# A decoder layer with expert gathers on one core: a new order of statements from the last projections to slot 47

## The chip, the cores and the metric

The kernel runs on one core of a Trainium2 chip. The metric is the device time of one execution in microseconds (us), as the median of several runs. The core has a matmul engine (PE; its weight loads are listed as PEld), a vector engine (DVE), a scalar engine (ACT), GpSimd (POOL), which here also issues the indirect gathers, and SyncE (SP), which issues the plain loads and stores. Sixteen DMA engines carry all transfers of the core.

## What is computed

One layer over 512 tokens of width 1024, batch 1, all in float32:

```python
h = x
h = h + hybrid_mixer(rms_norm(h, norm_mix), w_in, conv_w, ..., w_out, rel_bias)
h = h + peer(rms_norm(h, norm_ffn), w_query, sub_keys1, sub_keys2, expert_down, expert_up)
return rms_norm(h, norm_final)
```

The mixer projects the normed input, sends eight heads through attention over a window of 128 keys with sinks and a position bias, and eight heads through a Mamba-2 scan in chunks of 128 (convolution, decays, a state that is carried from chunk to chunk, a gate `z`, a norm), joins both and projects with `w_out`. The channel mixer is a lookup of experts:

```python
q = (xn @ w_query).reshape(b, s, PEER_HEADS, 2, PEER_HALF)          # 8 heads, two halves of 128
v1, i1 = top_k(q[..., 0, :] @ sub_keys1.T, 16); v2, i2 = top_k(q[..., 1, :] @ sub_keys2.T, 16)
top_s, pos = top_k(v1[..., :, None] + v2[..., None, :], 16)          # 16 of 256 pairs
u = expert_down[idx]                                                 # gathered rows
act = gelu(einsum('bthkd,btd->bthk', u, xb)) * softmax(top_s)
out = einsum('bthk,bthkd->btd', act, expert_up[idx])
```

## The kernel before, in words

**Tiles and slots.** The 512 tokens are four tiles of 128, which are also the four chunks `c` of the mixer. A *query* `q` is one head of one tile (32 in all); each has 16 *slots*, so there are 512 slots `s`. For each slot POOL gathers, by index, one row per token with the down and the up vector side by side: 128 rows of 8 KB, 1.05 MB. There are ten row buffers; slot `s` uses buffer `s % 10`, so `gather(s)` (L364 to L391) waits until slot `s - 10` is done. The first ten buffers lie in memory that the mixer used, and each waits for the end of its last user: rows 1 and 2 for `z_ps` 4 (the fourth `project_z`), row 3 for `y_ps` and `off_read`, row 4 for `mixS_ready` 4, row 5 for all scores, row 6 for `pv_ps` 4 (the last `attend`), row 9 for both `turn_mix` of chunk 3. Row 0 waits for the first `routed`, which `search_indices(0)` gives.

**One slot.** DVE's `dots(s0, n)` (L961) multiplies the down half of a landed row with the token and sums; ACT's `group` (L557) takes gelu and, once DVE's `gates` (L970) has multiplied with the softmax, writes a diagonal matrix; PE's `expert` (L1361) adds diagonal times up half into PSUM, four matmuls, and counts `row_free`. Up to slot 47 every fourth slot (3, 7, 11, ...) is added by DVE instead (`add_row`, L952), which counts `row_added`.

**One query.** PE's `query` (L1334) multiplies the normed tile with 1 MB of weights, `keyed` (L1352) the result with the keys; ACT copies both out; DVE's `search_halves`, `search_sums` and `search_indices` (L908 to L950) find the 16 pairs and write the row numbers.

**Weights of the queries.** SP loads them in one list. Queries 2 and 3 follow on `z_ps` 4 (L300 to L302). Query 4 follows on four `wo_half` and on the end of slot 14 (L303 to L307), in two halves of 512 KB each, as its place in memory is spread in pieces of 128 floats. `wo_half` counts the halves of the output projection: chunk 0 is done in one go by `out_half`, chunks 1 to 3 in 48 single `pieces` of one 128-row block each (L1385), 16 to a chunk; the fourth `wo_half` comes with the 16th piece. Queries 5 to 7 follow on eight `wo_half`. `query(q)` waits for its weights on PE:

```python
sp.wait_ge(sem("wo_half"), 4)
sp.wait_ge(sem("row_free"), PE_DONE[TOPK - 1])
for j in range(2):
    sp.dma_start(w_head[4][:, :, j, :], ...).then_inc(sem("wq_in4"), 16)
...
pe.wait_ge(sem(f"wq_in{q}"), 32 if q == 4 else 16)
```

**What sets the order.** Each engine runs its own list of calls, written out by hand, strictly in order; semaphores join the engines. Between the last projections and slot 47 (about 80 to 345 us) these lists interleave the four chunks of the mixer, the first five queries and the first 48 slots. From slot 48 on a loop with a fixed pattern runs. A wait that isn't met holds up everything behind it on its engine.

Of the kernel before, what the change touches and what calls it, by code (L numbers as in the profile page):

```python
# [49 lines left out]
S_Q = NXB + 2  # L50
# [40 lines left out]
def layer(nc, x, x_t, w_in_blocks, w_vd, norm_mix, conv_w, conv_b, dt_bias, a_log, d_skip, ssd_norm_w, sinks, w_out,  # L91
          rel_bias, bucket_line, norm_ffn, w_query, keys1_t, keys2_t, experts_du, norm_final, out):
    line_dram = nc.dram_tensor("line_scratch", (P, HEADS * LW), F32, kind="Internal").ap()
    with ExitStack() as ctx:
# [230 lines left out]
        def _(gp):  # L325
# [68 lines left out]
            gate(0)  # L394
            state_decay(1)
            skip(1)
            add_off(1)
            skip(2)
            gate(1)
# [12 lines left out]
            gather(10)  # L412
            gather(4)
# [6 lines left out]
            gather(14)  # L420
            gather(15)
            gather(16)
            gather(17)
# [7 lines left out]
        def _(act):  # L431
# [147 lines left out]

            dt_exps()  # L580
            values()
            decay_exps()
            ssd_start(0)
            ssd_decay(0)
# [7 lines left out]
            ssd_start(1)  # L592
            mixed(0, 1)
            mixed(0, 0)
            ssd_decay(1)
            softmax(1, 0)
            softmax(1, 1)
            squared_half(0)
            squared_half(1)
            turned(1, 0)  # L600
            transposed(0, 0)
            ssd_start(2)
            transposed(0, 1)
            turned(1, 1)
            gates_z(1)
            turned(1, 2)
            ssd_decay(2)
            query(0)
            keyed(0)
            turned(1, 3)  # L610
            gates_z(2)
            ssd_start(3)
            softmax(2, 0)
            softmax(2, 1)
            turned(2, 0)
            turned(2, 1)
            mixed(1, 1)
            query(1)
            turned(2, 2)
            keyed(1)  # L620
            turned(2, 3)
            exp_gates(0)
            group(0, 1)
            ssd_decay(3)
            gates_z(3)
            mixed(1, 0)
            mixed(2, 1)
            softmax(3, 0)
            turned(3, 0)
            softmax(3, 1)  # L630
            turned(3, 1)
            turned(3, 2)
            turned(3, 3)
            query(2)
            group(1, 1)
            mixed(2, 0)
            mixed(3, 1)
            group(2, 2)
            mixed(3, 0)
            group(4, 4)  # L640
            keyed(2)
            group(8, 4)
            exp_gates(1)
# [6 lines left out]
            group(28, 4)  # L650
            keyed(3)
            group(32, 4)
            group(36, 4)
            group(40, 4)
            query(4)
            exp_gates(3)
            group(44, 4)
            keyed(4)
# [24 lines left out]
        def _(dve):  # L683
# [308 lines left out]
            projected(S_K, qkT[:, 0, :])  # L992
            time_steps()
            projected(S_Q, qkT[:, 1, :])
            projected(S_Q + 1, qkT[:, 2, :])
            projected(S_Q + 2, qkT[:, 3, :])
            to_chunk_end()
            projected(S_Q + 3, qkT[:, 4, :])
            scores(0, 0)
            ssd_inputs(0)  # L1000
            ssd_segments(0)
            scores(0, 1)
            maxima(0)
# [5 lines left out]
            attended(0)  # L1009
            ssd_inputs(1)  # L1010
            ssd_segments(1)
            ssd_masks(1)
            scores(1, 0)
            scores(1, 1)
            maxima(1)
            add_projection(0, 0)
            add_projection(0, 1)
            ssd_state(1)
            ssd_diagonal(1)
            norm_ffn_tile(0, early_w)  # L1020
            ssd_inputs(2)
            go(v.tensor_copy(iota16, iota16i[:]))
            ssd_segments(2)
            ssd_masks(2)
            z_product(1)
            ssd_state(2)
            search_halves(0)
# [41 lines left out]
            add_projection(1, 1)  # L1069
            search_sums(2)  # L1070
# [8 lines left out]
            search_halves(3)  # L1079
            dots(32, 4)  # L1080
            gates(32, 4)
            add_projection(2, 1)
# [3 lines left out]
            search_indices(3)  # L1086
            dots(40, 4)
            gates(40, 4)
            add_projection(3, 0)
            dots(44, 4)  # L1090
            gates(44, 4)
            search_halves(4)
# [504 lines left out]
```

## Time and profile before

| | |
|---|---|
| median of 3 runs | 1539.23 us (1537.77 to 1543.08) |
| the profiled execution | 1540.8 us, of it 1539.0 us span |
| busy: PE, DVE, POOL, ACT | 1326.4, 1072.2, 660.8, 379.4 us |
| bytes moved | 570.80 MB, of it 536.90 MB by the gathers |
| mean granted TensorE clock | 0.953 |

Times in the views count from the span's start. A busy time tells how long an engine had work in hand, not that it sets the end; the chain of work that ended last and the table by stretch tell which engine the others waited for, stage by stage. The share of the DMA engines is a mean over all sixteen, and the GB/s beside it say what they moved.

### The profile page before, as it was taken

Reading aid. Unit: us, or ns where it says so; the run is one execution under the profiler, and the core shown is the slowest. Engines: PE = TensorE matmul, PEld = TensorE weight load, DVE = VectorE, ACT = ScalarE, POOL = GpSimd, SP = SyncE. Lnnn points to the kernel's source line nnn. Section 1 sums busy time; section 2 is a strip of 40 time slices with the busy share of each in tenths; the row PEclk is TensorE's granted clock in tenths of the full one; section 3 lists DMA queues with packets and bytes.
Section 4 is the critical chain, followed back from the end, with each engine's and each line's share of the span. In section 5 each row is a group of like instructions: output and inputs, shape, how many; then the busy total and the mean of one; then the engine's idle time right before and its main releaser. Section 6 shows DMA issues by size and latency. Waiting matters only on the chain.

```text
span 1539.0 us, 13720 instructions
## 1 busy us (share of the span) xinstructions
PE 1326.4 (86%) x4368; PEld 689.2 (45%) x4368; DVE 1072.2 (70%) x2665; ACT 379.4 (25%) x1007; POOL 660.8 (43%) x541
## 2 busy tenths in 40 slices
PE   8999989997778888888888988888888888789877
PEld 4556874443334444444444444444443434444433
DVE  3546898786777767677776776778677776767754
ACT  2114262121212222222222222222222222222221
POOL 0001135543455545445455444554544544554441
PEclk9999999999999999999999999999999999989998
DMA  7740069999999999999999999999999999999995
GB/s 254 195 166 1 28 255 408 408 421 417 419 421 415 422 421 409 421 413 411 421 421 406 412 421 408 422 415 412 399 422 421 418 422 401 423 416 414 408 421 225
DMA packets 88044, 570.80 MB, mean 371 GB/s; under 512 B 10115, under 2 KB 15524, under 8 KB 21540
## 3 DMA queue, kind: packets, MB, share of 16 engines
q0 software_dynamic: 73728, 536.90, 84.8%
q1 hardware_dynamic: 14244, 33.03, 6.4%
q8 instruction: 34, 0.56, 0.1%
q14 instruction: 38, 0.31, 0.1%
HBM read 566.23 MB, written 3.67 MB: 370 GB/s over the span
## 4 chain that ended last, share of the span: by engine, by line
DMA 51%; PE 33%; DVE 10%; ACT 3%; issue 2%; POOL 1%; SPq 0%; DVEq 0%; ACTq 0%; POOLq 0%
DMA arena<-in_experts_du_dram,arena 50%; PE ps L1374 21%; PE ps L1142 5%; DVE arena L965 5%; PE ps L1313 2%; ACT arena L571 1%; PE ps L1348 1%; DVE arena L977 1%; ACT arena L560 1%; POOL wide L389 1%; PE ps L1129 1%; PE ps L1165 0%; DVE arena L862 0%; PE ps L1157 0%; ACT arena L435 0%
## 5 line engine op out<-in xcount | busy, mean ns | idle before, releaser
L1374 PE MATMUL ps<-arena 128*128 128x512 f32 x1588 | 764.1, 629 | 119.7 <-ACT arena L571 119.5
L389 POOL DMA_INDIRECT arena<-in_experts_du_dram,arena x409 | 515.7, 1261 | 484.3 <-PE ps L1374 409.4
L1374 PEld LDWEIGHTS ps<-arena 128*128 128x128 f32 x1588 | 315.6, 203 | 535.5 <-issue 378.9
L965 DVE CUSTOM_DVE_ANT_0 arena<-arena,wide 128x1024 f32<-128x1024 f32 x204 | 246.8, 1224 | 120.9 <-DMA arena<-in_experts_du_dram,arena 120.0
L965 DVE CUSTOM_DVE_ANT_0 arena<-arena 128x1024 f32<-128x1024 f32 x205 | 248.1, 1225 | 112.4 <-DMA arena<-in_experts_du_dram,arena 111.4
L1374 PE MATMUL ps<-wide,arena 128*128 128x512 f32 x412 | 213.6, 644 | 71.3 <-ACT arena L571 71.0
L560 ACT ACTIVATE arena<-arena 128x4 f32<-128x4 f32 (+2 forms) x133 | 27.3, 205 | 929.6 <-DVE arena L965 929.6
L389 POOL DMA_INDIRECT wide<-in_experts_du_dram,arena x103 | 127.5, 1238 | 206.6 <-PE ps L1374 184.3
L571 ACT ACTIVATE arena<-ident,arena 128x128 f32<-128x128 f32 x500 | 160.6, 390 | 47.6 <-DVE arena L977 47.6
L1374 PEld LDWEIGHTS ps<-wide,arena 128*128 128x128 f32 x412 | 77.7, 199 | 172.7 <-ACT arena L571 94.4
L1142 PE MATMUL ps<-arena 128*128 128x512 f32 x192 | 83.2, 593 | 0.0
L1348 PEld LDWEIGHTS ps<-arena,wide 128*128 128x128 f32 x640 | 74.4, 192 | 8.7 <-issue 8.6
L965 DVE CUSTOM_DVE_ANT_0 wide<-wide 128x1024 f32<-128x1024 f32 x52 | 63.7, 1226 | 20.0 <-DMA wide<-in_experts_du_dram,arena 19.5
L1348 PE MATMUL ps<-arena,wide 128*128 128x128 f32 x640 | 74.8, 275 | 0.0
L965 DVE CUSTOM_DVE_ANT_0 wide<-wide,arena 128x1024 f32<-128x1024 f32 x51 | 62.4, 1224 | 16.0 <-DMA wide<-in_experts_du_dram,arena 15.5
L435 ACT ACTIVATE arena<-ps 128x256 f32<-128x256 f32 (+1 forms) x109 | 49.0, 449 | 53.2 <-PE ps L1348 17.2
L1313 PE MATMUL ps<-wide,arena 128*128 128x512 f32 x128 | 57.5, 593 | 0.0
L1142 PEld LDWEIGHTS ps<-arena 128*128 128x128 f32 x192 | 36.2, 190 | 44.7 <-issue 44.7
L977 DVE SCALAR_TENSOR_TENSOR arena<-arena 128x4 f32<-128x4 f32 (+2 forms) x133 | 29.7, 223 | 37.0 <-ACT arena L560 36.9
L343 POOL TENSOR_TENSOR wide<-arena,hrow 128x512 f32<-128x512 f32 x4 | 4.7, 1170 | 113.6 <-ACT arena L435 113.5
L912 DVE MAX8 arena<-arena 128x8 f32<-128x128 f32 x64 | 15.6, 286 | 47.9 <-ACT arena L435 47.8
L1348 PEld LDWEIGHTS ps<-arena 128*128 128x128 f32 x384 | 44.7, 192 | 5.3 <-issue 5.3
(181 smaller groups left out, 987.8 us busy)
## 6 DMA issues: line engine op xcount, KB each, us to landing
arena<-in_w_in_blocks_dram SPq DMA_DIRECT2D x16, 512.0 KB, 10.3
arena<-in_experts_du_dram,arena POOLq DMA_INDIRECT x409, 13.7
wide<-in_w_query_dram SPq DMA_DIRECT2D x5, 1024.0 KB, 9.8
wide<-in_w_out_dram SPq DMA_DIRECT2D x1, 4096.0 KB, 17.8
h<-in_x_dram SPq DMA_DIRECT2D x4, 512.0 KB, 9.2
arena<-in_w_query_dram SPq DMA_DIRECT2D x2, 1024.0 KB, 7.1
wide<-in_experts_du_dram,arena POOLq DMA_INDIRECT x103, 13.2
arena<-in_x_t_dram SPq DMA_DIRECT2D x3, 512.0 KB, 6.4
```

Of the source, the lines that this page charges most:

```text
L389: gp.indirect_dma_start(rows[b], None, experts_du, bass.IndirectOffsetOnAxis(ap=idx[:, (q // PH) % 2, q % PH * TOPK + i:q % PH * TOPK + i ...
L435: link(act, nc.scalar.activation(o, i, func, **kw), name, n)
L560: nc.scalar.activation(gel[:, part], pre[:, part], ACT.Gelu).then_inc(sem("gelu"), 1)
L571: nc.scalar.activation(diag(s), ident[:], ACT.Copy, scale=actv[:, s % 16:s % 16 + 1]).then_inc(sem("diag"), 1)
L912: half_step(s_, v.max(pval[:, s_, 0:8], sc[s_]))
L965: v.tensor_tensor_reduce(down, down, xn2[s // SLOTS % 2], 1.0, 0.0, ALU.mult, ALU.add, pre[:, s % 16:s % 16 + 1]).then_inc(sem("dots"), 1)
L977: v.scalar_tensor_tensor(actv[:, part], gel[:, part], gsum[:, q % 2, 1:2], eg[:, q % 2, part], ALU.mult, ALU.mult).then_inc(sem("act_ready ...
L1129: last = mm(ps[0][:, t * P:(t + 1) * P], ring[:, 0, k, :], xnT[:, t, k, :], start=(k == 0), stop=(k == KT - 1))
L1142: last = mm(bank[:].rearrange("p (t c) -> p t c", t=NT), ring[:, ring_slot(b), k, :], xnT[:, :, k, :], start=(k == 0), stop=(k == KT - 1))
L1313: ins = mm(ps[out_bank(c, b)][:], mixT[c][:, k, :], wo[:, k, b * 512:(b + 1) * 512], start=(k == 0), stop=(k == KT - 1), skip_group_check= ...
L1348: last = mm(ps[query_bank(q)][:, j * P:(j + 1) * P], w[:, k, j, :], xn2T[:, k, :], start=(k == 0), stop=(k == KT - 1))
L1374: last = mm(acc(t, b)[:], diag(s), up[:, b * 512:(b + 1) * 512], start=(s % SLOTS == 0), stop=False, skip_group_check=True)
```

## The change

Only the lists of calls of POOL, ACT, DVE and PE are reordered, from the last projections to slot 47. Every call is still made once, with the same buffers and waits; SP's list and the loop from slot 48 on are untouched. The list of PE, from the first scores on:

```diff
+            project(S_Q + 3)
             decay_sums()
-            project(S_Q + 3)
+            scores(0, 0)
             ssd_start(0)
-            scores(0, 0)
+            scores(0, 1)
             ssd_segments(0)
-            scores(0, 1)
             project_z(0)
...
-            ssd_segments(2)
-            query(0)
-            ssd_off(2)
-            ssd_state(2)
-            keyed(0)
-            ssd_diagonal(2)
             turn_probs(1, 3)
             attend(1)
+            query(0)
+            scores(2, 0)
+            ssd_state(2)
+            ssd_diagonal(2)
+            scores(2, 1)
+            keyed(0)
             project_z(2)
-            scores(2, 0)
-            ssd_start(3)
-            ssd_segments(3)
-            scores(2, 1)
-            project_z(3)
             turn_probs(2, 0)
             turn_probs(2, 1)
+            ssd_start(3)
+            query(1)
             turn_mix(1, 1)
-            query(1)
             turn_probs(2, 2)
             turn_probs(2, 3)
+            ssd_segments(3)
             keyed(1)
+            attend(2)
             turn_mix(1, 0)
-            attend(2)
+            project_z(3)
+            scores(3, 0)
             ssd_off(3)
-            scores(3, 0)
             scores(3, 1)
+            turn_mix(2, 1)
             ssd_diagonal(3)
-            turn_mix(2, 1)
+            turn_mix(2, 0)
             query(2)
             turn_probs(3, 0)
+            turn_probs(3, 1)
             experts(0, 1)
-            turn_probs(3, 1)
-            pieces(0, 1)
             turn_probs(3, 2)
-            turn_mix(2, 0)
+            turn_mix(3, 1)
             turn_probs(3, 3)
             attend(3)
-            pieces(1, 2)
-            turn_mix(3, 1)
+            pieces(8, 12)
+            turn_mix(3, 0)
             experts(1, 1)
-            turn_mix(3, 0)
+            pieces(0, 1)
             experts(2, 2)
-            pieces(2, 4)
-            pieces(4, 8)
             keyed(2)
             experts(4, 4)
-            pieces(8, 12)
+            query(3)
+            pieces(1, 2)
+            pieces(2, 4)
             experts(8, 4)
+            pieces(4, 8)
+            experts(12, 4)
             pieces(12, 16)
-            experts(12, 4)
             experts(16, 4)
+            experts(20, 4)
+            query(4)
+            keyed(3)
             pieces(16, 20)
-            experts(20, 4)
+            experts(24, 4)
             pieces(20, 24)
-            query(3)
-            experts(24, 4)
+            experts(28, 4)
             pieces(24, 28)
-            keyed(3)
-            experts(28, 4)
-            pieces(28, 32)
             experts(32, 4)
             pieces(32, 36)
+            pieces(28, 32)
             experts(36, 4)
             pieces(36, 40)
-            query(4)
             experts(40, 4)
-            pieces(40, 44)
             keyed(4)
             experts(44, 4)
+            pieces(40, 44)
             pieces(44, 48)
```

The list of POOL from row 0 on, and of DVE from the searches of query 0 on (its lines before, of chunks 0 to 2, are moved in the same way):

```diff
             add_off(2)
+            gate(2)
             gather(0)
-            gate(2)
             gather(1)
             skip(3)
+            add_off(3)
             gather(2)
             gather(5)
-            add_off(3)
+            gather(7)
             gather(3)
-            gather(7)
             gate(3)
+            gather(4)
             gather(10)
-            gather(4)
             gather(6)
...
             gather(13)
-            gather(14)
             gather(15)
             gather(16)
+            gather(14)
```

```diff
             search_halves(0)
             search_sums(0)
+            ssd_inputs(3)
+            z_product(2)
             search_indices(0)
-            attended(1)
-            ssd_diagonal(2)
-            ssd_norm(1)
-            scores(2, 0)
-            z_product(2)
-            ssd_inputs(3)
-            scores(2, 1)
-            maxima(2)
             ssd_segments(3)
+            ssd_norm(2)
+            ssd_masks(3)
             dots(0, 1)
-            ssd_norm(2)
+            attended(2)
             search_halves(1)
-            attended(2)
+            scores(3, 0)
+            ssd_state(3)
             gates(0, 1)
-            dots(1, 1)
-            scores(3, 0)
-            ssd_masks(3)
-            ssd_state(3)
             scores(3, 1)
             maxima(3)
             ssd_diagonal(3)
             z_product(3)
+            dots(1, 1)
+            ssd_norm(3)
             search_sums(1)
-            ssd_norm(3)
             dots(2, 2)
             gates(1, 1)
-            search_indices(1)
             attended(3)
...
             gates(4, 4)
+            search_indices(1)
             dots(8, 4)
-            add_projection(1, 0)
             gates(8, 4)
+            search_halves(2)
             dots(12, 4)
-            search_halves(2)
...
             gates(20, 4)
+            search_sums(2)
             search_indices(2)
+            add_projection(1, 0)
             dots(24, 4)
             gates(24, 4)
+            add_projection(1, 1)
+            dots(28, 4)
+            search_halves(3)
             add_projection(2, 0)
-            dots(28, 4)
             gates(28, 4)
```

ACT's list follows in the same way: `values` before `dt_exps`, the copies of each query and each `turn_mix` where PE now makes them, `query(4)` and `keyed(3)` between `group(24, 4)` and `group(28, 4)`.

## Rows read from the trace of the kernel before

**Rows 1.** The page: DMA share in 40 slices, and the chain that ended last, by engine

```profile
DMA  7740069999999999999999999999999999999995
DMA 51%; PE 33%; DVE 10%; ACT 3%; issue 2%; POOL 1%; SPq 0%; DVEq 0%; ACTq 0%; POOLq 0%
```

**Rows 2.** Table by stretch: us, PE busy (instructions), PEclk, DMA share, GB/s

```profile
109.00:182.00 73.00, 71.29 (x536) 1.00 0.04 11
205.00:215.00 10.00, 7.90 (x63) 1.00 0.13 33
215.00:240.00 25.00, 23.00 (x107) 1.00 0.95 350
312.00:345.00 33.00, 33.00 (x103) 0.97 1.01 421
```

**Rows 3.** Timeline of PE: scores, `project_z(3)`, `query(1)`, `attend(2)`; start, us, instruction, idle before

```profile
185.35 1.14 PE L1256 MATMUL ps<-arena 64*128 64x256 f32 x8 [2.52 <-DVE arena L862]
186.42 7.41 PE L1157 MATMUL ps<-arena 128*128 128x128 f32 x64
...
195.94 3.74 PE L1348 MATMUL ps<-arena,wide 128*128 128x128 f32 x32
...
201.28 3.68 PE L1281 MATMUL ps<-arena 128*128 128x64 f32 x32
```

**Rows 4.** Timeline of POOL: gathers of rows 0, 4 and 9

```profile
179.02 1.14 POOL L389 DMA_INDIRECT wide<-in_experts_du_dram,arena  x1 [9.14 <-DVE arena L949]
...
224.04 1.80 POOL L389 DMA_INDIRECT wide<-in_experts_du_dram,arena  x1 [3.24 <-DVE arena L849]
...
231.73 1.97 POOL L389 DMA_INDIRECT arena<-in_experts_du_dram,arena  x1 [2.77 <-PE ps L1298]
```

**Rows 5.** Timeline of DVE: `dots` of rows 12, 23 and 31

```profile
245.91 1.23 DVE L965 CUSTOM_DVE_ANT_0 arena<-arena 128x1024 f32<-128x1024 f32 x1 [0.39 <-DMA arena<-in_experts_du_dram,arena]
...
273.58 1.22 DVE L965 CUSTOM_DVE_ANT_0 arena<-arena 128x1024 f32<-128x1024 f32 x1
...
296.51 1.23 DVE L965 CUSTOM_DVE_ANT_0 arena<-arena 128x1024 f32<-128x1024 f32 x1 [1.48 <-DMA arena<-in_experts_du_dram,arena]
```

**Rows 6.** Load of query 4 (L306), issue and landing; packets by queue, 268 to 310

```profile
L306 SPq DMA_DIRECT2D arena<-in_w_query_dram x2: 659/663/667, 265.2 to 265.9; - x2
DMA to landing us min/median/max: 24.7/34.8/45.0
...
q0 software_dynamic: 2216, 16.14, 93.3%
q1 hardware_dynamic: 2078, 1.05, 8.9%
```

**Rows 7.** Timeline of PE: `experts(20,4)`, four pieces, `query(4)`

```profile
275.80 1.98 PE L1374 MATMUL ps<-wide,arena 128*128 128x512 f32 x4 [1.34 <-ACT arena L571]
277.62 3.60 PE L1374 MATMUL ps<-arena 128*128 128x512 f32 x8
281.05 3.60 PE L1313 MATMUL ps<-wide,arena 128*128 128x512 f32 x8
...
328.78 3.73 PE L1348 MATMUL ps<-arena 128*128 128x128 f32 x32
```

**Rows 8.** PE behind an idle: its timeline, and the table by stretch with its clock

```profile
364.03 5.86 PE L1374 MATMUL ps<-arena 128*128 128x512 f32 x8 [5.12 <-ACT arena L571]
...
364.00:368.00 4.00, 3.97 (x5) 0.50 1.02 424
```

**Rows 9.** Gather of row 34, gather of row 5 into an idle DMA: issue and landing

```profile
L389 POOL DMA_INDIRECT wide<-in_experts_du_dram,arena x1: 1862/1862/1862, 290.2 to 290.2; - x1
DMA to landing us min/median/max: 14.5/14.5/14.5
...
L389 POOL DMA_INDIRECT arena<-in_experts_du_dram,arena x1: 939/939/939, 212.6 to 212.6; - x1
DMA to landing us min/median/max: 5.5/5.5/5.5
```

More of the change, by code:

```diff
@@ L578, in final_squares @@
                 copy(xn2[t % 2][:, 512:], acc(t, 1)[:], "fin_sq", ACT.Square, accum_out=ss[:, 13:14])
+            values()
             dt_exps()
-            values()
             decay_exps()
+            ssd_decay(0)
             ssd_start(0)
-            ssd_decay(0)
             softmax(0, 0)
@@ L621, in _ @@
             turned(2, 3)
+            ssd_decay(3)
             exp_gates(0)
+            mixed(1, 0)
             group(0, 1)
-            ssd_decay(3)
+            mixed(2, 1)
             gates_z(3)
-            mixed(1, 0)
-            mixed(2, 1)
+            mixed(2, 0)
             softmax(3, 0)
+            query(2)
             turned(3, 0)
+            turned(3, 1)
             softmax(3, 1)
-            turned(3, 1)
             turned(3, 2)
             turned(3, 3)
-            query(2)
+            exp_gates(1)
+            mixed(3, 1)
             group(1, 1)
-            mixed(2, 0)
-            mixed(3, 1)
             group(2, 2)
+            keyed(2)
+            group(4, 4)
             mixed(3, 0)
-            group(4, 4)
-            keyed(2)
             group(8, 4)
-            exp_gates(1)
             group(12, 4)
@@ L646, in _ @@
             group(20, 4)
+            query(3)
             group(24, 4)
-            query(3)
+            query(4)
+            keyed(3)
+            group(28, 4)
             exp_gates(2)
-            group(28, 4)
-            keyed(3)
             group(32, 4)
+            exp_gates(3)
             group(36, 4)
             group(40, 4)
-            query(4)
-            exp_gates(3)
+            keyed(4)
             group(44, 4)
-            keyed(4)
             for q in range(OUT_HEADS, NQ):
@@ L1087, in _ @@
             dots(40, 4)
+            add_projection(2, 1)
             gates(40, 4)
@@ L1415, in _ @@
             project(S_Q + 2)
+            project(S_Q + 3)
             decay_sums()
-            project(S_Q + 3)
+            scores(0, 0)
             ssd_start(0)
-            scores(0, 0)
+            scores(0, 1)
             ssd_segments(0)
-            scores(0, 1)
             project_z(0)
@@ L1425, in _ @@
             ssd_state(0)
+            ssd_segments(1)
             turn_probs(0, 1)
@@ L1431, in _ @@
             turn_mix(0, 1)
-            ssd_segments(1)
+            scores(1, 0)
             turn_mix(0, 0)
-            scores(1, 0)
+            ssd_off(1)
             out_half(0, 0)
-            ssd_off(1)
             scores(1, 1)
-            ssd_diagonal(1)
             ssd_state(1)
@@ L1441, in _ @@
             turn_probs(1, 0)
+            turn_probs(1, 1)
+            ssd_diagonal(1)
+            ssd_segments(2)
+            ssd_start(2)
             project_z(1)
             transpose_normed(0, 0)
-            ssd_start(2)
-            turn_probs(1, 1)
+            ssd_off(2)
+            turn_probs(1, 2)
             transpose_normed(0, 1)
-            turn_probs(1, 2)
-            ssd_segments(2)
-            query(0)
-            ssd_off(2)
-            ssd_state(2)
-            keyed(0)
@@ L1453, in _ @@
-            ssd_diagonal(2)
             turn_probs(1, 3)
             attend(1)
-            project_z(2)
-            scores(2, 0)
-            ssd_start(3)
-            ssd_segments(3)
-            scores(2, 1)
-            project_z(3)
+            query(0)
+            scores(2, 0)
+            ssd_state(2)
+            ssd_diagonal(2)
+            scores(2, 1)
+            keyed(0)
+            project_z(2)
             turn_probs(2, 0)
             turn_probs(2, 1)
+            ssd_start(3)
@@ L1491, in _ @@
-            pieces(4, 8)
             keyed(2)
             experts(4, 4)
-            pieces(8, 12)
+            query(3)
+            pieces(1, 2)
+            pieces(2, 4)
             experts(8, 4)
+            pieces(4, 8)
+            experts(12, 4)
             pieces(12, 16)
-            experts(12, 4)
             experts(16, 4)
+            experts(20, 4)
+            query(4)
+            keyed(3)
             pieces(16, 20)
-            experts(20, 4)
+            experts(24, 4)
             pieces(20, 24)
-            query(3)
```

56 lines of the change are left out of this document (27 added, 29 removed).

## The prediction

> **What bounds the kernel now.** The page comes first: in its 40 slices the DMA engines are full from the seventh slice on, and over half of the chain that ended last is landings of expert rows [rows 1]. Each of the 512 slots gathers one row of 1.05 MB. The table by stretch says how full [rows 2]: 421 GB/s in 312 to 345 us, so one row per 2.49 us, but 33 GB/s in 205 to 215 and 350 in 215 to 240. Behind the change nothing but the stream of rows sets the end. So the change is worth what it does to the idle time of the DMA engines up to slot 47, in the front (before 240 us) and in the saturated part. A wait there is harmless while gathered or issued rows remain (ten buffers), and costs its full length once the DMA engines have nothing left to fetch.
>
> **The front.** Nothing is removed or added; I lay the new lists out with the durations of the rows. The last projections, `values` and `dt_exps`, and the steps of chunks 0 and 1 on all four engines change places among themselves. PE is busy for 71.3 of the 73 us from 109 to 182 [rows 2] and does the same work there, so I cost these edits at nothing, PE's work being the cover. Without it each us would reach `project_z(3)`, next in line. The swaps among the gathers (7 before 3, 10 before 4, 14 behind 16) change which row comes first, not how many are outstanding.
>
> That step decides, since `z_ps` 4 frees the buffers of rows 1 and 2 and the loads of query weights 2 and 3. It now ends at 193.8 us [rows 3]. In the new list it stands behind `query(1)` (3.6), `attend(2)` (3.5), `keyed(1)`, two `turn_mix` and four `turn_probs` (0.44 each, 3.1), 10.2 us together, and fills about 2.4 us in which PE was idle before it, the 2.52 us wait above all [rows 3]: 193.8 + 10.2 - 2.4 = 201.6, say 202, eight late. Row 0 follows at about 192 instead of 179 [rows 4], because `search_indices(0)` moves behind chunk 2; that is one row in an empty stretch, and its `dots` are moved as well.
>
> The last buffers come free earlier. From 202 PE has left, up to `turn_mix(3,0)`: two scores, `ssd_off`, `ssd_diagonal`, query 2, four `turn_probs`, three `turn_mix`, one expert, `attend(3)` and four pieces, 20.7 us, with about the 4 us of waits that it has in 205 to 240 now [rows 2]: 227. Row 9 is issued then, against 231.73; row 4 at about 219 against 224.04 [rows 4]. On VectorE this rests on `search_indices(1)` going behind `attended(3)` and `search_sums(1)` behind `ssd_norm(3)`.
>
> Between 202 and 227 there are two weight loads and rows 1, 2, 5, 7, 3, 4, 10, 6, 8 to fetch, eleven times 2.49 = 27.4 us: the DMA engines hardly run dry, where they now lose most of 205 to 215. Full from 203.8 on, the two loads and the rows to 12 take 14 x 2.49 = 34.9 us, and with 1.5 us of landing row 12 is there at 240.2; `dots` find it at 245.91 now [rows 5]. The stretch with one or two rows outstanding ran at 350 instead of 421 GB/s, 4.2 us lost in 25 [rows 2]; the new one can lose 0 to 4.2, and I take 1.8, since most of its rows are asked for a little before they can be fetched. Row 12 at 242: the front gains **3.9 us** (1.5 to 5.7).
>
> **The saturated part.** Here one move outweighs the rest. SyncE loads the weights of query 4 (L305 to L307) once four `wo_half` are done and slot 14 is through. PE's `query(4)` waits for both halves (L1336). Now that load is issued at 265.20, its halves land 24.7 us and 45.0 us after their issues [rows 6], at 289.9 and 310.9, and `query(4)` runs at 328.78 [rows 7]: covered, with 18 us to spare, by six groups of experts, 24 pieces and a query. In the new list only `experts(16,4)` and `experts(20,4)` stand between the piece that lets the load go and `query(4)`, and everything behind `query(4)` on PE waits with it: `keyed(3)`, the pieces, `experts(24,4)`, and through them the gathers from row 34 on.
>
> - Load issued: row 14 is now fourth behind row 12 (13, 15, 16, 14) and lands at 252; two `dots`, the gate and its diagonal (3.5) later `experts(12,4)` start and take 5.2; `pieces(12,16)`, moved behind them, take 3.4. That is 264.2, against 265.2 now.
> - PE there: row 23 is eleven rows behind row 12, 242 + 27.4 = 269.4. From `dots` of row 23 to `experts(20,4)` it takes 2.2 us now (273.58 to 275.80), and these take 5.4 [rows 5, 7]. PE stands at `query(4)` at **277**.
> - How long the rows last: slots up to 23 are done, so rows up to 33 can be fetched (that of 32 needs `search_indices(2)`, that of 33 slot 23's `add_row`, both before 282). While the two queues share the engines a row takes 2.8 us: row 23 to row 31 takes 22.9 us now [rows 5]. Ten rows: the last lands at 297.4, and then the gathers are at an end.
> - Load landed: while rows flow, its 2048 pieces of 512 B go at some 52 per us, about one for each packet of a row, 2078 packets against 2216 [rows 6]. From 267 to 296 that is 1500; the 540 left, 34 per engine, have the engines for themselves and take 1 to 2 us. Both halves have landed at **298.5**, after a wait of 21.5 us on PE.
> - Restart: `query(4)` 3.6, `keyed(3)` 0.45, `pieces(16,20)` 3.4, one expert 1.7, so 9.2 us; the clock stood at half (1.2 GHz) after an idle of 5.12 us, and eight matmuls took 5.86 instead of 3.6 us [rows 8], so 2 more (0 to 4). Gather 34 is issued at 310, and a gather into an idle DMA lands 5.5 us later: row 34 at **315.5**. Now it is issued at 290.21 and lands 14.5 later, at 304.7 [rows 9]. That is 10.8 us late.
>
> After that nothing makes up for it. PE has 32 pieces at 0.86, 18 experts at 1.72, a query and two `keyed`, 63 us, until the last piece at 361.5; rows 34 to 57 need 24 x 2.49 = 59.8 us from 313, so the DMA engines are just kept full, as they are now [rows 2]. The half clock can recur; the later weight loads are the same bytes. The 10.8 us stay, the front's 3.9 already counted.
>
> **The sum.** The profiled execution took 1540.8 us (span 1539.0 and 1.8 around it), 1.6 over the median of 1539.23. On it the new one would be 1551.6; against the median I predict 1539.2 + 10.8 = **1550**. Ends: front 1.5 to 5.7 gives +13.2 to +9.0, clock -2 to +2, so +7 to +15: 1546 to 1554.
>
> **A rule against the row.** The row shows the two queues taking turns packet by packet, and 45.0 us to landing [rows 6]. The Trainium skill (DMA: Bandwidth & Descriptors, section Queues, rings and completion order) says that an engine drains a whole packet, typically 9 to 17 descriptors, from one queue before it turns to the next. If a turn of the load carried that many of its 512 B pieces against one piece of a row, its 128 pieces per engine would be through in 8 to 14 turns, by my estimate under 10 us, and the time would be that of the first rival. The measured 45.0 us in this same stretch speaks against it, so the rule gets that rival's small chance.
>
> **The rivals.**
> - *Faster, the load lands in time.* If it lands within about 13 us of issue, `query(4)` never waits and the front's gain stays: 1539.2 - 3.9 = 1535.3. For it: 1.05 MB fetched by a gather landed 5.5 us after issue when the engines were free [rows 9]. Against it: this very load's 24.7 and 45.0. 0.08.
> - *Covered by the ring.* PE waits, but expert 24 comes through before row 33 has landed; then the DMA engines never idle. It decides at a landing by 288 (297.4 less 9.2), 24 us after issue. That is what one half takes alone [rows 6], so it needs an earlier load or a front gain that is small while the load isn't delayed. 1536 to 1543; 0.12.
> - *Dearer.* The load keeps its pace of 45 us though the gathers have ended: landed at 309.5, 11 us more, 1561. Nothing else is then on the engines, so I hold it for unlikely: 0.05.
> - *The change does nothing.* Could only be if all moved steps had slack; `query(4)` loses 50 us of cover, so it is in the second rival's chance.
>
> **How the numbers follow.** A measurement here tells about 0.3%, 4.6 us, from no change. Forecast 0.75, all slower; dearer 0.05, slower; covered 0.12, of it 0.10 within 0.3% and 0.02 faster; in time 0.08, of it 0.06 faster and 0.02 within. Faster 0.08, same 0.12, slower 0.80. The range 1541 to 1556 holds the forecast with its ends and part of the covered case, and leaves out faster and dearer.
>
> **What would show it.** Right: `z_ps` 4 near 202; GB/s near 400 from 204 on with no dip like 205 to 215; SyncE's load at 262 to 267; a wait of about 20 us before `query(4)` on PE, released by the DMA; 10 to 15 us near 298 to 311 in which almost nothing is moved; row 34 landing near 315. Wrong: the load landed at once, or GB/s above 400 through 290 to 310; then the time falls to the rivals' 1535 to 1543. If the hole is there but row 12 lands at 246 as now, the front gained nothing and the time is near 1554.

## The result, and the profile after

The changed kernel takes 1557.06 us (median of 5 runs, 1553.23 to 1560.63), the kernel before 1539.93 beside it (5 runs): a ratio of 1.0113, 95% interval 1.0096 to 1.013. It is 17 us slower. The forecast was 1550, slower, with a range up to 1556: the direction and the place were right, the size was 7 us short.

The table by stretch of the new kernel, PE alone, with the columns of [rows 2]:

```profile
109.00:182.00 73.00, 70.31 (x520) 1.00 0.03 8
205.00:215.00 10.00, 8.08 (x43) 0.74 0.89 348
207.00:245.00 38.00, 32.33 (x154) 0.87 0.96 381
...
300.00:305.00 5.00, 0.15 (x1) 0.50 0.51 171
305.00:310.00 5.00, 5.00 (x29) 0.62 0.01 3
310.00:315.00 5.00, 5.00 (x20) 1.00 0.00 0
315.00:320.00 5.00, 5.00 (x13) 1.00 0.39 121
```

The dip of 205 to 215 us is gone (348 GB/s, 33 before). In its place stands a hole from 303 to 318: against 421 GB/s, the four last stretches lost 16.5 us of transfer (20 - 5 x 295 / 421). What made it stands in the timeline of PE; columns start, us, instruction, idle before:

```profile
197.60 7.31 PE L1157 MATMUL ps<-arena 128*128 128x128 f32 x64
...
278.88 1.98 PE L1374 MATMUL ps<-wide,arena 128*128 128x512 f32 x4 [2.30 <-ACT arena L571]
280.70 3.60 PE L1374 MATMUL ps<-arena 128*128 128x512 f32 x8
304.85 5.72 PE L1348 MATMUL ps<-arena 128*128 128x128 f32 x32 [20.55 <-DMA arena<-in_w_query_dram]
310.40 0.61 PE L1357 MATMUL ps<-arena 128*128 128x128 f32 x4
310.85 3.60 PE L1313 MATMUL ps<-wide,arena 128*128 128x512 f32 x8
314.29 1.88 PE L1374 MATMUL ps<-wide,arena 128*128 128x512 f32 x4
```

`project_z(3)` is the first row. `experts(20,4)` end at 284.30, then PE idles 20.55 us for the weights of query 4, and `query(4)` takes 5.72 us instead of 3.73 [rows 7]. The load itself (its issue and landing, as in [rows 6], then the packets of both queues from 275 to 305):

```profile
L306 SPq DMA_DIRECT2D arena<-in_w_query_dram x2: 663/667/671, 271.5 to 272.2; - x2
...
DMA to landing us min/median/max: 24.4/28.5/32.6
```

```profile
q0 software_dynamic: 1387, 10.04, 81.3%
q1 hardware_dynamic: 2080, 1.05, 12.5%
```

And POOL's timeline with the gathers of rows 4, 9, 33 and 34 (the first two are those of [rows 4], the last that of [rows 9]):

```profile
223.82 0.98 POOL L389 DMA_INDIRECT wide<-in_experts_du_dram,arena  x1 [4.65 <-DVE arena L849]
...
233.55 0.96 POOL L389 DMA_INDIRECT arena<-in_experts_du_dram,arena  x1 [1.38 <-PE ps L1298]
...
287.96 1.68 POOL L389 DMA_INDIRECT arena<-in_experts_du_dram,arena  x1 [1.95 <-DVE h L958]
316.44 0.94 POOL L389 DMA_INDIRECT wide<-in_experts_du_dram,arena  x1 [26.80 <-PE ps L1374]
```

Between gather 33 and gather 34 POOL stands still for 26.80 us: the ring of ten buffers is empty.

The 8 KB packets of the gather queue, counted 128 to a row by the start of the last, tell where the time went along the kernel. The 13th row is through at 244.0 us before and 245.2 after, the 34th at 298.9 and 303.2, the 35th at 301.7 and 321.1, the 60th at 373.4 and 394.8, the 512th at 1524.4 and 1541.9. The loss is there at the 35th row, some 2 us of it are made up later, and the rest stays to the end. Profiles do not all begin alike: the first matmul of L1165 (`values`) starts at 65.11 us before and at 66.08 after. From it to the 13th row it is 178.9 us before and 179.1 after, so the front gained nothing; 3.9 us had been forecast.

Two questions follow: is the wait the whole loss, and where is the front's gain?

### The profile page after: what moved, and what is told of

Its sections match the earlier page's. It is cut to its first block, busy times and chain, and to the rows that moved or that the text cites. A ratio compares the mean times of both kernels' runs of the same rounds, so it can differ in the third digit from the quotient of the medians.

```text
span 1557.5 us, 13720 instructions
## 1 busy us (share of the span) xinstructions
PE 1332.9 (86%) x4368; PEld 695.3 (45%) x4368; DVE 1074.4 (69%) x2665; ACT 376.6 (24%) x1005; POOL 650.5 (42%) x541
## 4 chain that ended last, share of the span: by engine, by line
DMA 47%; PE 36%; DVE 10%; ACT 3%; issue 2%; POOL 1%; SPq 0%; DVEq 0%; ACTq 0%; POOLq 0%
DMA arena<-in_experts_du_dram,arena 44%; PE ps L1374 23%; PE ps L1142 5%; DVE arena L965 5%; PE ps L1313 2%; DMA arena<-in_w_query_dram 2%; PE ps L1348 2%; ACT arena L571 1%; ACT arena L435 1%; DVE arena L977 1%; ACT arena L560 1%; DMA wide<-in_experts_du_dram,arena 1%; PE ps L1165 0%; PE ps L1157 0%; PE ps L1237 0%
## 5 line engine op out<-in xcount | busy, mean ns | idle before, releaser
L1374 PE MATMUL ps<-arena 128*128 128x512 f32 x1588 | 753.6, 622 | 100.6 <-ACT arena L571 100.2
L389 POOL DMA_INDIRECT arena<-in_experts_du_dram,arena x409 | 508.2, 1243 | 468.1 <-PE ps L1374 406.3
L1374 PE MATMUL ps<-wide,arena 128*128 128x512 f32 x412 | 224.8, 673 | 84.3 <-ACT arena L571 83.9
L389 POOL DMA_INDIRECT wide<-in_experts_du_dram,arena x103 | 122.6, 1191 | 233.2 <-PE ps L1374 212.7
L1142 PE MATMUL ps<-arena 128*128 128x512 f32 x192 | 83.0, 593 | 0.0
L1348 PE MATMUL ps<-arena 128*128 128x128 f32 x384 | 47.5, 285 | 20.6 <-DMA arena<-in_w_query_dram 20.6
L1313 PE MATMUL ps<-wide,arena 128*128 128x512 f32 x128 | 57.2, 593 | 0.0
```

The lines of the kernel that those rows point to most:

```text
L389: gp.indirect_dma_start(rows[b], None, experts_du, bass.IndirectOffsetOnAxis(ap=idx[:, (q // PH) % 2, q % PH * TOPK + i:q % PH * TOPK + i ...
L1142: last = mm(bank[:].rearrange("p (t c) -> p t c", t=NT), ring[:, ring_slot(b), k, :], xnT[:, :, k, :], start=(k == 0), stop=(k == KT - 1))
L1313: ins = mm(ps[out_bank(c, b)][:], mixT[c][:, k, :], wo[:, k, b * 512:(b + 1) * 512], start=(k == 0), stop=(k == KT - 1), skip_group_check= ...
L1348: last = mm(ps[query_bank(q)][:, j * P:(j + 1) * P], w[:, k, j, :], xn2T[:, k, :], start=(k == 0), stop=(k == KT - 1))
L1374: last = mm(acc(t, b)[:], diag(s), up[:, b * 512:(b + 1) * 512], start=(s % SLOTS == 0), stop=False, skip_group_check=True)
```

## The experiments

**1. The wait alone taken away, from the new order.**

```diff
# PE
 experts(20, 4)
-query(4)
 keyed(3)
...
 pieces(36, 40)
+query(4)
 experts(40, 4)
# ACT: query(4) from behind group(24, 4) to behind group(40, 4)
```

> The changed kernel with query(4) alone put back to where it stood before (ahead of experts(40,4) on PE, behind group(40,4) on ACT); everything else stays in the new order. Theory A (PE's wait for the weights of query 4, 20.55 us in the trace, and the hole of the DMA engines behind it are the loss; the rest of the new order neither gains nor costs much): the hole is worth 15.3 us (the 35th row starts 17.9 us after the 34th instead of 2.6), so 1557.1 - 15.3 = 1541.8 (1539 to 1545), no wait over 3 us ahead of query(4), DMA share 1.0 from 255 us on. Rival B (the new front and the other moves carry a good part of the loss, which the ring of ten buffers would else have covered): 1548 to 1554.

Measured: 1539.99 us (12 runs), ratio to the kernel before 1.0005 (0.9995 to 1.0015). Timeline of PE around `query(4)`:

```profile
330.24 3.60 PE L1313 MATMUL ps<-wide,arena 128*128 128x512 f32 x8
333.67 3.73 PE L1348 MATMUL ps<-arena 128*128 128x128 f32 x32
```

No wait, full duration of 3.73 us, and the 17 us are gone. The place of `query(4)` is the whole loss: with it back, the other moves together differ from the kernel before by no more than the interval, -0.8 to +2.3 us.

**2. The wait alone put in, into the old order.**

```diff
 query(3)
+query(4)
 experts(24, 4)
...
 pieces(36, 40)
-query(4)
 experts(40, 4)
```

> The kernel before with query(4) alone moved forward on PE, to behind query(3) and ahead of experts(24,4). Theory A: PE is there at 288, the rows up to 33 have landed at 302, the load ends 1 us behind them, then 3.6 for the query, 2 for the half clock and 1.7 for slot 24: gather 34 is issued at 310.7 instead of 290.2 and lands at 316 instead of 304.7, so 1539.9 + 11.5 = 1551 (1548 to 1555). Rival B (the wait alone is mostly covered): below 1545.

Measured: 1551.07 us, ratio 1.0077 (1.0055 to 1.0099). The load landed 24.6 and 37.8 us after its issues at 265.0 and 265.7. The rows of PE and of POOL:

```profile
303.54 5.47 PE L1348 MATMUL ps<-arena 128*128 128x128 f32 x32 [13.59 <-DMA arena<-in_w_query_dram]
```

```profile
285.88 0.94 POOL L389 DMA_INDIRECT arena<-in_experts_du_dram,arena  x1 [0.30 <-issue]
311.00 0.94 POOL L389 DMA_INDIRECT wide<-in_experts_du_dram,arena  x1 [24.18 <-PE ps L1374]
```

The same hole in the other order: one statement is enough for it. It costs 11.9 us here, behind a wait of 13.59 us instead of 20.55.

**3. The same load in half as many pieces.** In the new order, `mixT` of chunks 1 and 3 change places in memory, so that the weights of query 4 get a place that a load can fill in pieces of 1 KB.

```diff
-mixT = [slot(13)..., *(xconv[:, :, c * P:(c + 1) * P] for c in range(3))]
+mixT = [slot(13)..., *(xconv[:, :, c * P:(c + 1) * P] for c in (2, 1, 0))]
...
-w_head.insert(4, xconv...[:, :, 0::3, :])
+w_head.insert(4, xconv...[:, :, 2:4, :])
...
-sp.dma_start(w_head[4][:, :, j, :], w_query[4]...[:, :, j, :])
+sp.dma_start(xconv[:, 4 * j:4 * j + 4, 2 * P:4 * P], w_query[4]...[:, 4 * j:4 * j + 4])
```

> The changed kernel with the weights of query 4 in two neighbouring blocks instead of two that lie apart (mixT of chunks 1 and 3 change places), so that the load is 1024 pieces of 1 KB instead of 2048 of 512 B; same bytes, same conditions, same order of statements. Theory A' (the load takes turns with the gathers piece by piece, 52 per us, so the number of pieces sets its time): 1024 pieces take 20 us, landed about 294 instead of 304.8; gather 34 is issued some 10 us earlier (306), so 1557.1 - 10 = 1547 (1544 to 1550). Rival (the load's bytes or a fixed share of the engines set its time): lands at 303 to 305 and the time stays at 1555 to 1558.

Measured: 1550.4 us (4 runs), ratio 1.007 (1.0045 to 1.0094). The load's landing, and the row of `query(4)`:

```profile
DMA to landing us min/median/max: 14.7/19.8/24.9
```

```profile
298.47 6.26 PE L1348 MATMUL ps<-arena 128*128 128x128 f32 x32 [12.30 <-DMA arena<-in_w_query_dram]
```

Same bytes, half the pieces: 14.7 and 24.9 us instead of 24.4 and 32.6, and the kernel is 6.7 us faster than the changed one. That is 3 us less gained than expected: the load was issued 1.6 us later than in the changed kernel and landed at 298.4 instead of about 294, PE still came 12.30 us too early, and `query(4)` took 6.26 us. The packets of both queues from 276 to 298:

```profile
q0 software_dynamic: 1097, 8.00, 88.1%
q1 hardware_dynamic: 1056, 1.05, 14.2%
```

While gathers run, it is mainly the number of pieces that sets the load's time: the counts stay near one to one, 1056 against 1097 here and 2078 against 2216 in [rows 6], which is what the prediction's "about one for each packet of a row" says. The Trainium skill (DMA: Bandwidth & Descriptors, section Queues, rings and completion order) has an engine take a whole packet of typically 9 to 17 descriptors from one queue before it turns to the next; the counts exclude that such a turn of the load met a single piece of a row, as the load would then, by the prediction's estimate, have landed long before PE came to wait. They do not exclude turns of equal length on both queues, since they tell the number of pieces and not their order.

**4. `query(4)` in between.** From run 1, `query(4)` on PE where a wait of some 6 us was to be expected.

```diff
 experts(28, 4)
-pieces(24, 28)
+query(4)
 experts(32, 4)
+pieces(24, 28)
 pieces(32, 36)
...
-query(4)
 experts(40, 4)
# ACT: query(4) from behind group(40, 4) to behind group(32, 4)
```

> The new order with query(4) on PE between experts(28,4) and experts(32,4), and pieces(24,28) behind experts(32,4). PE is there near 309.6 us, the load of its weights lands near 315.5, so PE waits 5 to 7 us. Theory (a wait on PE costs nothing while issued rows remain): the rows issued by then last to about 321, experts(32,4) free the next buffer at about 321, so at most the start of one gather is lost, 0 to 3 us: 1540 to 1543. Rival (a wait on PE costs its length): 1546 to 1547.

Measured: 1549.8 us, ratio 1.0072 (1.0059 to 1.0085). PE's row, and the table by stretch (columns as in [rows 2]):

```profile
315.64 6.71 PE L1348 MATMUL ps<-arena 128*128 128x128 f32 x32 [7.21 <-DMA arena<-in_w_query_dram]
```

```profile
310.00:315.00 5.00, 0.00 (x0) 0.65 1.01 412
315.00:320.00 5.00, 4.36 (x20) 0.50 1.03 428
320.00:325.00 5.00, 5.00 (x21) 0.83 0.28 118
325.00:330.00 5.00, 5.00 (x13) 1.00 0.80 251
330.00:335.00 5.00, 5.00 (x13) 1.00 0.98 395
335.00:340.00 5.00, 5.00 (x13) 1.00 0.46 195
340.00:345.00 5.00, 5.00 (x13) 1.00 0.72 228
```

Dearer than either theory. During the wait the DMA engines run on at 412 and 428 GB/s, so the ring does cover it; but `query(4)` then runs at half clock and takes 6.71 us, and the rows are at an end at 320. That hole costs 5.6 us (10 - 5 x 369 / 421). A second one from 335 to 345 costs 5.0 us (10 - 5 x 423 / 421): the move of `pieces(24, 28)` put 12 pieces (24 matmuls), 10.46 us, between two groups of experts. The first hole follows a delay of PE of 10.2 us, 7.21 of wait and 2.98 of slow clock, so the ring covered less than half of it: the theory had the mechanism, but without the slow clock it came to 3 us at most. The second hole is of this run's own making, so the run as a whole prices no wait.

**5. The idle of PE in the front filled.** From run 1: eight matmuls whose result nobody uses, in the 1.92 us of PE before `scores(3,1)`, behind which the granted clock was 0.50 from 211.0 for 6.8 us.

```diff
 ssd_off(3)
+for k in range(KT):
+    mm(ps[1][:, 0:P], w_head[1][:, k, 0, :], xn2T[:, k, :], start=(k == 0), stop=(k == KT - 1))
 scores(3, 1)
```

> e1 with eight more matmuls (query 1's weights again, into the bank that query(2) writes later; their result is not used) between ssd_off(3) and scores(3,1) on PE, where PE idles 1.9 us. Theory C (behind that idle TensorE's clock stood at half, 1.2 GHz, from 209.8 to 216.6, which made attend(3) about 3 us late, and with it rows 6, 9 and on): no half clock there, attend(3) ends 2 to 3 us earlier, and the time is 1.5 to 3 us under e1. Rival (VectorE sets the pace there, or the clock is at full in e1 too): same as e1 within 1 us.

Measured: 1540.73 us, ratio 1.0017 (1.0005 to 1.0029). The stretch 205 to 215, first run 1, then this run:

```profile
205.00:215.00 10.00, 8.08 (x48) 0.80 0.80 315
```

```profile
205.00:215.00 10.00, 9.84 (x81) 1.00 0.82 320
```

The clock is full there, and `query(2)` ends 3.3 us earlier (217.38 instead of 220.68). But PE then waits for ScalarE, 1.59 us and 0.62 us more behind it, the half clock comes back at 221.1, and `attend(3)` ends at 229.28 instead of 229.73:

```profile
218.97 0.66 PE L1268 MATMUL ps<-ident,arena 128*128 128x128 f32 x4 [1.59 <-ACT arena L435]
```

Nothing is gained: PE was not what the front waited for.

**6. More of POOL beside VectorE.** In the new order VectorE has more long instructions than before that run beside a tensor operation of POOL. To the run 1 kernel, eight operations of 0.45 us whose result nobody uses are added on POOL:

```diff
 state_decay(2)
+for i in range(8):
+    link(gp, g.tensor_tensor(ones[:], ident[:], tri[:], ALU.mult), "extra", n)
 add_off(2)
```

> The new order with query(4) late (1539.99 us) plus eight extra POOL tensor operations whose result nobody uses, placed behind state_decay(2), where POOL was idle (171.3 to 177.5 us) and VectorE ran ssd_norm(1) (171.17 to 175.0 us). Theory (VectorE operations are stretched by POOL operations beside them, and VectorE sets the pace of the front): the operations of ssd_norm(1) that read two inputs from memory take about 2 to 3 us more in sum, project_z(3) and row 13 come 1 to 2.5 us later, and the time is 1541 to 1543 us. Rival (the long VectorE operations of the new order have another cause): ssd_norm(1) stays at 3.9 us, row 13 stays, and the time is 1540. A third way: the stretch is there, but slack ahead of project_z(3) takes it up; then ssd_norm(1) grows and the time stays at 1540.

Measured: 1541.17 us, ratio 1.0011 (1.0 to 1.0022). Two instructions of `ssd_norm(1)` on VectorE, in run 1 and in this one (whose lines stand two further down):

```profile
173.16 0.22 DVE L702 SCALAR_TENSOR_TENSOR sq<-sm,sq 128x1 f32<-128x1 f32 x1
...
174.25 0.75 DVE L849 SCALAR_TENSOR_TENSOR arena<-wide,sm,wn 128x512 f32<-128x512 f32 x1
```

```profile
173.38 0.50 DVE L704 SCALAR_TENSOR_TENSOR sq<-sm,sq 128x1 f32<-128x1 f32 x1
...
174.98 1.03 DVE L851 SCALAR_TENSOR_TENSOR arena<-wide,sm,wn 128x512 f32<-128x512 f32 x1
```

Each grew by 0.28 us. `ssd_norm(1)` grew from 3.8 to 4.8 us, less than the 2 to 3 expected, as short POOL operations hold VectorE up only shortly. `project_z(3)` ends 1.8 us later and the 13th row is through 1.9 later, so a delay of VectorE there does reach the rows; POOL's own list was not what came late, as its next operation still waited 2.35 us for VectorE. The profiled execution is the slowest of the twelve (1545.42 us); in the medians the difference is about 1 us, inside the interval of run 1.

**7. The first slots' work behind chunk 3.** From run 1, VectorE's `dots(0,1)`, `search_halves(1)`, `gates(0,1)` and `dots(1,1)` behind `ssd_norm(3)`, and what belongs to them on the other engines:

```diff
# DVE
-dots(0, 1)
...
-search_halves(1)
...
-gates(0, 1)
...
-dots(1, 1)
 ssd_norm(3)
+dots(0, 1)
+search_halves(1)
+gates(0, 1)
+dots(1, 1)
# ACT: mixed(3, 1), group(0, 1) ahead of exp_gates(1); PE: experts(0, 1), turn_mix(3, 1) behind attend(3)
# POOL: gather(10) behind gather(8)
```

> The new order with query(4) late, and the first slots' work put behind the end of chunk 3: on VectorE dots(0,1), search_halves(1), gates(0,1) and dots(1,1) (about 7.0 us in sum, 203.4 to 219.1 us) go behind ssd_norm(3); on ACT group(0,1) goes behind mixed(3,1); on PE experts(0,1) and turn_mix(3,1) go behind attend(3); on POOL gather(10) goes behind gather(8). Theory (VectorE's own list is what sets when the last buffers come free): attend(3) ends 4 to 5 us earlier than the 229.7 us of the run with query(4) late, gather 4 starts near 220 instead of 224.8, row 13 comes 3 to 4 us earlier and the time is 1536 to 1537.5. Rival (PE or the DMA engines set the front): chunk 3 ends earlier on VectorE but row 13 does not move, and the time stays within 1 us of 1540. Against both: row 0 is now used later, so the buffers of rows 10 and 11 come free later; if that decides, row 13 is late and the time is 1541 or more.

Measured: 1547.54 us, ratio 1.005 (1.0031 to 1.007), the case that spoke against both theories. Counted from the end of `project_z(3)`, gather 4 starts at 16.1 us instead of 18.9, but gather 9 at 36.6 instead of 28.5. POOL's rows of gathers 4, 10 and 9, and VectorE's `gates(0,1)`:

```profile
222.24 1.34 POOL L389 DMA_INDIRECT wide<-in_experts_du_dram,arena  x1 [4.74 <-DVE arena L849]
...
237.40 1.66 POOL L389 DMA_INDIRECT wide<-in_experts_du_dram,arena  x1 [5.48 <-PE ps L1374]
242.70 1.28 POOL L389 DMA_INDIRECT arena<-in_experts_du_dram,arena  x1 [3.64 <-PE ps L1298]
```

```profile
232.64 0.22 DVE L977 SCALAR_TENSOR_TENSOR arena<-arena 128x1 f32<-128x1 f32 x1 [7.07 <-ACT arena L560]
```

`gates(0,1)` waits 7.07 us for ScalarE, which now does chunk 3 first, and `attended(3)`, behind it, comes late. PE shows a further cost, its `attend(3)`:

```profile
222.37 7.09 PE L1281 MATMUL ps<-arena 128*128 128x64 f32 x32
```

Behind PE's waits for ScalarE the granted clock is 0.50 from 222 to 238, and `attend(3)` takes 7.09 us instead of the 3.79 of run 1. So the run as a whole does not price the moved statements alone. The 7 us that VectorE was spared brought gather 4 only 2.8 us: VectorE then idled 2.55 us for PE's scores of chunk 3 (at 207.34), which had been covered before.

**8. Less moved: `search_halves(1)` alone.**

```diff
-search_halves(1)
 scores(3, 0)
...
 ssd_norm(3)
+search_halves(1)
 search_sums(1)
```

> The new order with query(4) late (1539.99 us), and on VectorE search_halves(1) alone (2.7 us) moved from behind attended(2) to behind ssd_norm(3); the first slots stay where they were. The run that moved 7 us of slot work found an idle of 2.55 us on VectorE behind PE instead, gather 4 2.6 us earlier, and the first slots late. Theory (VectorE's list sets when gather 4 starts until PE and ScalarE are next in line, which is 1 to 2.5 us away): gather 4 starts at 222.5 to 224 instead of 224.83, row 13 comes 0.5 to 1.5 us earlier, and the time is 1538.5 to 1539.5, ratio to the kernel before 0.999 to 1.0. Rival (PE and ScalarE are as late as VectorE): gather 4 and row 13 stay within 0.4 us, the time is 1540 to 1541.

**9. And `attended(3)` before the slots.**

```diff
 search_sums(1)
+attended(3)
 dots(2, 2)
 gates(1, 1)
-attended(3)
```

> As the run with search_halves(1) behind ssd_norm(3), and attended(3) moved on VectorE from behind gates(1,1) to behind search_sums(1), since there attend(3) had ended at 226.51 us but attended(3) began at 230.72, turn_mix(3,0) waited 1.47 us on PE for it, and gather 9 started behind that. Theory (VectorE's order decides when gather 9 starts): the idle of 1.47 us before turn_mix(3,0) goes, gather 9 starts 1 to 1.5 us earlier against project_z(3), row 13 comes 0.5 to 1.5 us earlier, and the time is 1537.5 to 1539.5. Rival (the rows behind gather 9 wait for the DMA engines or for the first slots): gather 9 moves, row 13 does not, and the time is 1539.5 to 1540.5.

**10. And `dots(1,1)` behind the norm.**

```diff
-dots(1, 1)
 ssd_norm(3)
+dots(1, 1)
 search_halves(1)
```

> As the run with search_halves(1) and attended(3) moved, and dots(1,1) on VectorE from ahead of ssd_norm(3) to behind it. There gate(3) on POOL took 2.24 us, beside the 1.22 us of dots(1,1), where the same operation of the other chunks takes 1.27, and ssd_norm(3) waited for it. Theory (an operation of VectorE with two inputs from memory that began first holds up the POOL operation beside it): gate(3) takes 1.27 us, ssd_norm(3) begins 0.8 to 1 us earlier against project_z(3), gather 4 with it; search_halves(1) and what follows come 0.2 to 0.5 us later, so row 13 moves by less than 0.5 us and the time is 1537.5 to 1539.5. Rival (gate(3) is long for another reason, such as the PSUM or DMA traffic beside it): it stays at 2.2 us and ssd_norm(3) comes later by the idle that is no longer filled; the time is 1538.5 to 1540.

Measured, with us counted from the end of `project_z(3)`:

| | gather 4 | gather 9 | 13th row | median us | ratio to before |
|---|---|---|---|---|---|
| changed kernel | 18.9 | 28.6 | 40.3 | 1557.06 | 1.0113 |
| run 1 | 18.9 | 28.5 | 39.6 | 1539.99 | 1.0005 (0.9995 to 1.0015) |
| run 8 | 17.5 | 28.2 | 39.1 | 1539.51 | 0.9998 (0.9987 to 1.0009) |
| run 9 | 17.5 | 26.8 | 38.2 | 1538.21 | 0.9991 (0.9981 to 1.0001) |
| run 10 | 16.7 | 26.6 | 38.5 | 1540.66 | 1.0001 (0.999 to 1.0013) |

The first three columns come from one profiled execution each. The changed kernel and runs 1, 3 and 4 have the same statements up to there; in their four traces gather 4 starts at 18.9, gather 9 at 27.9 to 28.6, and the 13th row is at 39.6 to 40.3, which is how far such traces differ by themselves. Each moved statement of VectorE brings the gather that waits for it forward by more than that, and run 9 the 13th row by 1.4 us. Gather 4 in run 8, gather 9 in run 9 and the length of `gate(3)` in run 10 came as the theories of those runs said. So VectorE's order is one of the things that hold the front up. The times follow only within what a measurement can tell: none of the three is shown to be faster than the kernel before, and the 1540.66 of run 10 lies above the ranges of its theory and of its rival. In run 10 gather 4 is the earliest and the 13th row is not: the rows that count there are others.

Run 10 also shows one of the long instructions by itself. POOL's `gate(3)` in the changed kernel, VectorE's instruction beside it, and `gate(3)` in run 10:

```profile
216.93 2.24 POOL L362 TENSOR_TENSOR wide<-wide,arena 128x512 f32<-128x512 f32 x1 [0.86 <-DVE arena L730]
```

```profile
216.82 1.23 DVE L965 CUSTOM_DVE_ANT_0 arena<-arena 128x1024 f32<-128x1024 f32 x1
```

```profile
216.65 1.27 POOL L362 TENSOR_TENSOR wide<-wide,arena 128x512 f32<-128x512 f32 x1 [0.86 <-DVE arena L730]
```

With `dots(1,1)` begun 0.11 us ahead of it, `gate(3)` takes 2.24 us; with `dots(1,1)` moved, 1.27. The new order had put `dots(1,1)` right there.

## Why the prediction was wrong in size

- **The wait, right.** PE was forecast at `query(4)` at 277 and the load landed at 298.5, a wait of 21.5 us; it was 284.30 and 304.8, a wait of 20.55. From the load's first issue to its last landing 34.3 us were forecast, measured 33.3. "About one for each packet of a row" was borne out by run 3.
- **The restart, right.** From landing to gather 34 it was 11.5 us by the forecast, 11.6 by the trace. The 2 us for the half clock (0 to 4) are the 5.72 against 3.73 us of `query(4)`.
- **"After that nothing makes up for it", nearly right.** 19.4 us at the 35th row, 17.5 at the last.
- **The step that failed: "the front gains 3.9 us (1.5 to 5.7)".** It gained none: 178.9 and 179.1 us from the first matmul of L1165 to the 13th row, and the ratio of 1.0005 of run 1, which keeps the whole new front. The 13th row was forecast through at 240.5 (242 less 1.5 of landing) and was at 245.2. Of these 4.7 us, 1.0 is the later start of the profile, 1.9 the later end of `project_z(3)` beyond that (204.9 instead of 202), and 1.8 lie between that end and the row. This last part is the term "the new one can lose 0 to 4.2, and I take 1.8": from 207, once the transfers have started, to 245 the DMA engines moved 381 GB/s, which loses 3.6 us in 38. They were short of gathers to serve. Gather 4 was costed 17 us behind `project_z(3)` and gather 9 at 25; they came at 18.9 and 28.6.
- **Why the gathers were late.** I laid out PE's list and took VectorE's for covered. Runs 8 and 9 show that it wasn't: `search_halves(1)` ahead of `ssd_norm(3)` was worth 1.4 us at gather 4, and `attended(3)` behind the first slots 1.5 us at gather 9. Run 10 adds 0.9 us at gather 4 for `dots(1,1)`. With the first two moved (run 9) the 13th row comes 38.2 us behind `project_z(3)`, against 38.5 forecast and 40.3 in the changed kernel. The half clock from 209.8 is not the cause: run 5 takes it away, and PE waits for ScalarE instead.
- **Why `project_z(3)` was late.** I took the moved work as 10.2 us and let it fill 2.4 us of PE's idle. From the first matmul of L1165 to that step PE was busy 117.1 us before and 128.1 after, 11.0 more, and idle 4.2 and 3.5, so only about 0.8 was filled.
- **The rest.** Rows 13 to 16 came 3.0 us apart instead of 2.5 (16th row: 251.3 before, 254.2 after), 1.7 us that the front's end does not hold. With the 4.7 us this is most of the 7.3 us by which the load of query 4 left late (271.5 instead of 264.2), and everything behind it with it. PE's `experts(4,4)`, in the changed kernel and in run 1:

```profile
240.31 3.58 PE L1374 MATMUL ps<-wide,arena 128*128 128x512 f32 x4 [2.80 <-ACT arena L571]
```

```profile
239.80 1.98 PE L1374 MATMUL ps<-wide,arena 128*128 128x512 f32 x4 [1.40 <-ACT arena L571]
```

They wait longer in the changed kernel and run at half clock, and the gather of row 15 that waits for them is issued 6.75 us behind that of row 13, against 4.01 in run 1. From the 13th to the 16th row it takes 7.3 us before, 7.4 in run 1 and 8.3 to 10.1 in the other nine traces of the new order, also where the clock is full there (8.5 in run 8). So it is hardly chance, and the half clock is not all of it; the rest stays open.
- **The sum with the measured front.** The prediction's own last sentence gave 1554 for "the hole is there but row 12 lands at 246". It is 1557, the rows 13 to 16 among the difference.
- **The rivals.** Neither did the load land in time nor did the ring cover the wait. The dear one, a load that keeps its slow pace when the gathers end, was wrong as well.

## What to carry to other kernels

A statement that waits for a load on an in-order engine waits for the load's time less the work that stands between the load's issue and the statement; count that cover in the new order, with the load's time taken beside the other queue's traffic, before counting what the reordering may gain. A gain in a part where several engines are each nearly full must be laid out for each of them: taking work off one gains only up to the next one in line (here 2.8 us for 7 us of work). And a small load between gathers was cheaper in fewer, larger pieces: some 25 us in 1024 (run 3) instead of some 45 in 2048 (the kernel before).

## What was not expected of the hardware

VectorE and POOL hold each other up, and in the cases shown here the instruction that began first goes through. In the changed kernel an instruction of VectorE on one element per partition, 0.22 us elsewhere, takes 1.20 us when a POOL operation has begun 0.09 us ahead of it, and both end together; POOL's row first, VectorE's second:

```profile
209.77 1.27 POOL L356 TENSOR_TENSOR wide<-wide,arena 128x512 f32<-128x512 f32 x1 [2.57 <-DVE arena L823]
```

```profile
209.86 1.20 DVE L977 SCALAR_TENSOR_TENSOR arena<-arena 128x1 f32<-128x1 f32 x1
```

Between 105 and 240 us this lengthens VectorE's instructions by 2.7 us in the order before (three of them) and by 5.4 us in the new one (six, and a little on a seventh), each by 0.7 to 1.2 us, so the same instructions take longer in one order than in the other. The Trainium skill (SBUF — State Buffer, section Who interferes with whom) says that an instruction of VectorE with two inputs from SBUF contends with a GpSimd instruction that reads SBUF, that the shared pair of ports is an exclusive lock and that the order of issue decides who is blocked; runs 6 and 10 agree with that. Two of the six, a CAST and a TENSOR_SCALAR, have one tensor as input, and the rule on two inputs does not cover them.
